# Sparse attention's compression: two positions in one product, keys and values over all 128 partitions, and two plan steps

## The diff under test

Position 2k lies on partitions 0 to 63 and position 2k+1 on 64 to 127, and one product takes both: 16 products over 128 partitions for keys and 16 for values, in place of 32 and 32 over 64 partitions. The weights are laid out to match (the same 1 MB in one transfer). VectorE writes the windows with 8 additions over 64 partitions in place of 2 over 128. The key and the value products are separate plan steps: `nsa` has 23 steps instead of 22, ScalarE and VectorE pass the extra one empty, and the weights' slot is held one step longer.

```diff
-            attend = weave([("gates", 32 * (i != 1), 1), ("nsa", 22, 1), ("core", 14, 0.7)])
+            attend = weave([("gates", 32 * (i != 1), 1), ("nsa", 23, 1), ("core", 14, 0.7)])
...
-                    nsa=[("cw", 0, 0, 1)], ...
+                    nsa=[("cw", 0, 0, 2)], ...
...
-        GP_ = at(scr + 512, 32, 15)
+        GP_ = at(scr + 512, 2, 16, 15)
...
-            CW = slot2(("cw", i, 0), 32, 64)
+            CW = slot2(("cw", i, 0), 2, 16, 64)
             yield
             pe.wait_ge(*landed2("cw", i, 0))
             pe.wait_ge(*XV[i, "gp"])
-            for k in range(32):
-                pe.matmul(bank(2)[0:64, 0:nb], CW[0:64, k, :], GP_[0:64, k, 0:nb], start=k == 0, stop=k == 31)
-            for k in range(32):
-                m = pe.matmul(bank(3)[0:nb, 64:128], GP_[64:128, k, 0:nb], CW[64:128, k, :], start=k == 0, stop=k == 31)
+            for k in range(16):
+                pe.matmul(bank(2)[0:64, 0:nb], CW[:, 0, k, :], GP_[:, 0, k, 0:nb], start=k == 0, stop=k == 15)
+            yield
+            for k in range(16):
+                m = pe.matmul(bank(3)[0:nb, 64:128], GP_[:, 1, k, 0:nb], CW[:, 1, k, :], start=k == 0, stop=k == 15)
             m.then_inc(XP.next((i, "kc")), 1)
...
-            for hf in R2:
-                e = ve.tensor_tensor(GP_[:, 16 * hf:16 * hf + 16, 0:nb], kv3[:, :, hf:hf + nb], bc(posT[:, 16 * hf:16 * hf + 16], 2, nb), ADD)
+            for kv in R2:
+                p = slice(64 * kv, 64 * kv + 64)
+                for par in R2:
+                    for hf in R2:
+                        e = ve.tensor_tensor(GP_[64 * par:64 * par + 64, kv, 8 * hf:8 * hf + 8, 0:nb], kv3[p, par::2, hf:hf + nb],
+                                             bc(posT[p, 16 * hf + par:16 * hf + 16:2], 2, nb), ADD)
             e.then_inc(XV.next((i, "gp")), 1)
+            yield
             yield
...
-        ck = [I[n][L].reshape(32, 64, 64).transpose(1, 0, 2).reshape(64, 2048)
+        ck = [I[n][L].reshape(16, 128, 64).transpose(1, 0, 2).reshape(128, 1024)
               for n in ("nsa_cmp_wk_2", "nsa_cmp_wv_2")]
-        acc["cmpw"].append(cat(ck, 0))
+        acc["cmpw"].append(cat(ck, 1))
```

More of the change, by code:

```diff
@@ L283, in build @@
                     tm=[("t", 0, 0, 3)] + [("t", n, 2 * n + 2, (7, 7, 11, 11, 13)[n - 1]) for n in range(1, 6)],
-                    nsa=[("cw", 0, 0, 1)], gates=[("g", n, 2 * n, 4 * (n // 2) + 3) for n in range(16)],
+                    nsa=[("cw", 0, 0, 2)], gates=[("g", n, 2 * n, 4 * (n // 2) + 3) for n in range(16)],
                     mix=[("b", n, 2 * n + 2, 2 * n + 3) for n in R4] + [("o", n, 12 + n, 12 + (n | 1)) for n in R4] + [("ga", 0, 19, 21)],
```

## The computation

```python
CMP_LEN, CMP_STRIDE, HEAD_DIM, S = 32, 16, 64, 256
n_cmp = (S - CMP_LEN) // CMP_STRIDE + 1               # 15
tok = jnp.arange(n_cmp)[:, None] * CMP_STRIDE + jnp.arange(CMP_LEN)[None, :]

def compress(kv, w):                                  # w: (32 * 64, 64)
    blk = kv[:, tok] + cmp_pos                        # (B, 15, 32, 64)
    return blk.reshape(B, n_cmp, CMP_LEN * Dh) @ w

kc = compress(k_cmp, cmp_wk)
vc = compress(v_cmp, cmp_wv)
# scores, softmax and output over kc, vc; beside them attention over selected blocks and a window
...
def peer_ffn(x, ...):     # behind the mix: 8 heads x 16 experts for each position
    ...
```

## The kernel as it stood

| what | value |
|---|---|
| median of 3 runs | 2912.97 us |
| profiled execution, own time | 2918.89 us |
| its span | 2917.1 us |
| mean granted TensorE clock | 0.869 |
| TensorE busy | 2371.4 us (81%) |
| VectorE / ScalarE / GpSimd busy | 1390.1 / 1310.5 / 737.8 us |
| chain that ended last | PE 50%, DMA 20%, DVE 13%, ACT 12% |

### One profiled run, no edit

How to read it: one execution, slowest core, us unless ns; L and a number is a source line. 1 busy time by engine, 2 the same in 40 slices (tenths; PEclk the granted TensorE clock), 3 DMA queues, 4 the chain that set the end, 5 groups by cost and what they waited for, 6 DMA issues and landing times.

```text
span 2917.1 us, 34012 instructions
## 1 busy us (share of the span) xinstructions
PE 2371.4 (81%) x13488; PEld 2003.1 (69%) x13488; DVE 1390.1 (48%) x3171; ACT 1310.5 (45%) x2339; POOL 737.8 (25%) x615
## 2 busy tenths in 40 slices
PE   7987998969999999878786788687698878666676
PEld 6766887856884878867665777566587766565554
DVE  3564333341001133474656764545765644676444
ACT  1551112110000220466755667764557674556665
POOL 0010112110000000232334323333322423334564
PEclk9988999989999999987777898899797988776666
DMA  6221111123433577998889999999998999999997
GB/s 257 87 89 58 59 65 58 51 101 126 163 144 139 218 271 288 395 420 347 306 348 422 403 421 383 409 408 415 396 420 355 407 366 420 401 380 351 421 421 318
DMA packets 109999, 839.34 MB, mean 288 GB/s; under 512 B 12176, under 2 KB 12432, under 8 KB 13968
## 3 DMA queue, kind: packets, MB, share of 16 engines
q0 software_dynamic: 73728, 536.90, 45.6%
q1 hardware_dynamic: 36112, 300.25, 26.2%
HBM read 836.06 MB, written 1.05 MB: 287 GB/s over the span
## 4 chain that ended last, share of the span: by engine, by line
PE 50%; DMA 20%; DVE 13%; ACT 12%; issue 3%; POOL 1%; SPq 0%; DVEq 0%; POOLq 0%; ACTq 0%
DMA mem<-in_puv,mem 19%; PE psm L431 10%; PE psm L2142 7%; PE psm L439 5%; PE psm L1712 5%; DVE mem L2186 4%; ACT mem L2160 4%; PE psm L718 3%; PE psm L2017 3%; PE psm L1247 3%; PE psm L1350 2%; PE psm L1904 2%; ACT L2155 1%; PE psm L733 1%; PE psm L435 1%
## 5 line engine op out<-in xcount | busy, mean ns | idle before, releaser
L2142 PE MATMUL psm<-mem 128*128 128x128 f32 x4096 | 706.6, 331 | 365.3 <-ACT mem L2160 364.7
L2142 PEld LDWEIGHTS psm<-mem 128*128 128x128 f32 x4096 | 587.4, 172 | 480.4 <-ACT mem L2160 464.8
L2170 POOL DMA_INDIRECT mem<-in_puv,mem x512 | 618.0, 1207 | 1111.0 <-PE psm L2142 1036.0
L2186 DVE CUSTOM_DVE_ANT_0 mem<-mem 128x1024 f32<-128x1024 f32 x512 | 624.5, 1225 | 436.2 <-DMA mem<-in_puv,mem 435.4
L2160 ACT ACTIVATE mem<-mem 128x1024 f32<-128x1024 f32 x512 | 588.8, 1150 | 16.7
L431 PE MATMUL psm<-mem 128*128 128x256 f32 (+2 forms) x1504 | 352.6, 398 | 32.6 <-DVE mem L1180 17.1
L431 PEld LDWEIGHTS psm<-mem 128*128 128x128 f32 x1504 | 293.2, 198 | 91.3 <-issue 29.5
L2155 ACT ACTIVATE mem<-mem 128x1 f32<-128x1 f32 x512 | 101.8, 199 | 457.2 <-DVE mem L2186 456.3
L1712 PE MATMUL psm<-mem 128*128 128x256 f32 x1024 | 245.4, 392 | 0.5 <-ACT mem L1426 0.5
L1712 PEld LDWEIGHTS psm<-mem 128*128 128x128 f32 x1024 | 195.9, 197 | 27.7 <-ACT mem L1426 0.9
L439 PEld LDWEIGHTS psm<-mem 128*128 128x128 f32 x1408 | 178.7, 192 | 45.2 <-issue 22.0
(11 more groups left out here) (357 smaller groups left out, 2435.5 us busy)
## 6 DMA issues: line engine op xcount, KB each, us to landing
mem<-in_w2g SPq DMA_DIRECT2D x64, 1024.0 KB, 8.9
mem<-in_w SPq DMA_DIRECT2D x18, 2048.0 KB, 8.3
mem<-in_pwq SPq DMA_DIRECT2D x32, 1024.0 KB, 11.5
mem<-in_w2f SPq DMA_DIRECT2D x28, 1024.0 KB, 10.1
mem<-in_wgu SPq DMA_DIRECT2D x11, 2048.0 KB, 7.9
mem<-in_w2t SPq DMA_DIRECT2D x20, 1024.0 KB, 11.9
mem<-in_w2b SPq DMA_DIRECT2D x16, 1024.0 KB, 10.7
mem<-in_w2o SPq DMA_DIRECT2D x16, 1024.0 KB, 9.6
```

The source lines that it names most:

```text
L2142: m = pe.matmul(bank(6 + c // 4)[:, tsl(c % 4)], GR[n % PING][:, 1024 + c * 128:1152 + c * 128], ident, is_transpose=True, start=k == 0 an ...
L2170: po.indirect_dma_start(GR[n % PING], None, A[f"puv{i // 2}"], bass.IndirectOffsetOnAxis(ap=IX[i % 2][:, k:k + 1], axis=0)).then_inc(gsem[ ...
L2186: ve.tensor_tensor_reduce(out=GR[n % PING][:, 0:1024], in0=GR[n % PING][:, 0:1024], in1=X[:, i % 2, :], scale=1.0, scalar=0.0, op0=MUL, op ...
```

## Timing with the edit

Faster: a run takes 1.3% less time than it did.

The changed kernel takes 2873.54 us (median of 4 runs, 2870.77 to 2875.68) against 2912.67 us (median of 4 runs, 2907.26 to 2915.78): a ratio of 0.9867, 95% interval 0.985 to 0.9884, 39 us less. The predicted 2897 us had 16 us of it; the direction was right, and the time lies under the range.

The account below looks back on a forecast made before the run. It took TensorE's compression to bound tile 0, and expert gathers waiting for TensorE's transposes to bound tiles 1 to 3. Savings of 6 + 11 less 1 us for additions made 16 us off 2913: 2897 us, range 2883 to 2910.

Parts of the forecast that it names:

- a record's cost hangs on columns and not on partitions: In TensorE's compression, a record's columns stay the same, so it should cost the same over 128 partitions as over 64.
- the forecast's way to a slower kernel: Compression records over 128 partitions cost twice, TensorE saves nothing, additions and order leave 2919 us; slower by over 0.3%: 0.05.
- the block falls to 6.0 us in tile 0 and 5.5 us in tile 3: TensorE's compression block halves from 12.0 us in tile 0 and 10.9 us in tile 3, as half the products remain.
- both terms of the sum: The two savings: 6 us of tile 0's chain of waits, and 11 us in tiles 1 to 3 through the gathers.
- tiles 1 to 3 give 11 us through the gathers: A shorter block starves the expert gathers less: up to 5.4 us a tile, 16 in all, put at 11 us.
- VectorE's eight additions cost 1 us: Some 1.5 us more VectorE time a tile, mostly hidden in tile 0, delaying other tiles' dot products by 1 us in all.
- the finer plan moves the time by a few us either way: The extra plan step shifts the compression's neighbours, for a few us faster or slower; not in the sum.

## Review

### Why the prediction had the direction right and missed the size

**The main cause of the measured outcome.** The change takes 39 us off because it removes two costs, of which only one was forecast: the time of half of the products, and a half-speed clock that the products had brought on. An f32 product shows in the trace as two records, so the compression was 128 records a tile and is now 64. In the kernel before, these 128 records over 64 partitions, back to back, brought TensorE's granted clock from 2.4 to 1.2 GHz in the block (from 1.00 to 0.50, with TensorE busy 7.00 of 7.00 us), and everything behind ran at half speed until it rose: in tile 3 eight records of a gate product took 3.52 us instead of 1.73. In the changed kernel the clock is at 1.00 through the compression's own products in tiles 0, 2 and 3 (in tile 2 it fell between the halves, for 3.4 us). With 128 records as before, in one step as before, but over 128 partitions, the kernel took 2891.81 us against 2912.58: 21 us with no product less. At the full clock these records cost the same over 64 partitions as over 128, and the half-speed stretches at the compression of tiles 0, 2 and 3 went from 41.0 to 3.4 us, so the clock is what gave them. With half of the records, still in one step, it took 2880.71 us, 11 us less again; with keys and values in two steps as well, 2873.54 us. The sizes depend on the order in which the parts are taken. With the products in two steps, doubling the 64 records again cost 16 us and not 11. And with half of the products left out and the rest kept over 64 partitions, the kernel took 2880.31 us, so the shorter row alone gave the clock back as well: it was at 1.00 through the compression in the same three tiles.

**That a record's cost hangs on columns and not on partitions:** right, and measured at one clock. At 1.00 the value record takes 56 ns over 64 partitions (the kernel before with only the plan step split) and 56 ns over 128. So the forecast's way to a slower kernel, twice the cost for a record over 128 partitions, is out. The median weight load of a key record went from 135 to 138 ns when its partitions doubled. This agrees with the Trainium skill, "TensorE: Matmul & The Clock Gate", section "LDWEIGHTS (loading the stationary operand)", which says that the load's time goes by the columns and not by the contraction rows.

**That the block falls to 6.0 us in tile 0 and 5.5 us in tile 3:** this is the step that failed, and both terms of the sum rest on it. It halved durations of 79 and 108 ns a record, which had been read at a clock that fell during the block; at the full clock a record is 56 to 59 ns, and the block 3.84 us in tile 0. What the slow clock cost the work behind the block was put at nothing. The sign was in the rows: with 64 moving columns a value record took 108 ns in tile 0, key records took 79 ns there and 61 in tile 3, and a stretch with the granted clock of 0.50 stood among the rows that the forecast was made from, and was read for its empty DMA alone.

**That tiles 1 to 3 give 11 us through the gathers:** the mechanism was right, and this term missed by most. By the starts of the tiles' first experts in the two traces, tiles 1 to 3 gave 11.6, 9.7 and 15.5 us, 36.8 in all, and tile 0 gave 7.7 instead of 6.0. The forecast had capped a tile at 5.4 us, half of its block. But the slow stretch was longer than the block, 17.1 us against 10.9 in tile 3, since the expert transposes and gate products behind it ran at half clock as well. In the 40 us around that block the DMA engines stood still for 8.0 us, and in the changed kernel they didn't.

**That VectorE's eight additions cost 1 us:** they take 1.5 us more in tile 3, as estimated (2.53 us for eight, where two had taken 1.04). In tile 1 TensorE waited 3.1 us for them ahead of the compression, where it had waited 1.2. What that costs the kernel can't be told from the scatter of the runs: the kernel with half of the products left out kept the two additions and took 2880.31 us; the one with pairs in one step had the eight, as many records, and took 2880.71.

**That the finer plan moves the time by a few us either way:** right. An empty step in the kernel before, for the order alone, gave 2906.54 us against 2911.45. The split of the old products gave 2894.71 us: in tiles 0, 2 and 3 the clock had risen again before the value products began (77 ns a key record in tile 0, but 56 a value record). With the pairs the kernel took 2880.71 us in one step and 2873.54 in two; their intervals overlap, so this part isn't settled.

**What stays open.** In tile 1 the clock is at 0.50 for part of the compression in every kernel run. In the changed one it had fallen 4.5 us before the block began, so something else brings it down there. Ahead of that fall TensorE was idle for part of the time (busy 2.29 of 4.00 us); whether that is the reason wasn't tried. Open too is what in the row matters besides its partitions: over 64 partitions, 64 key records alone lost the clock in tile 0 (the old products split in two steps), while 32 key and 32 value records didn't.

### What to carry to other kernels

Before a duration of TensorE is scaled, read the granted clock of its stretch. Here the work itself had brought the clock down, so with half of the records the block went to a third (12.0 to 3.84 us), and its neighbours gained too. A long row of short products over 64 partitions is a suspect even where TensorE is shown busy all the time. Laid over 128 partitions such a record cost the same here (56 ns at the full clock), and the row was half as long. Where other engines wait for TensorE to free buffers, look at the whole slow stretch (17.1 us in tile 3) and not only at the block that began it (10.9 us).

### What the runs showed of the hardware that wasn't expected

The granted clock fell to 0.50 in a stretch in which TensorE was busy 5.00 of 5.00 us, and in the last 2.3 us before the fall it had done only key records of 64 partitions with 7 moving columns (tile 0). The Trainium skill, "TensorE: Matmul & The Clock Gate", Part 1, says that "the default state is throttled, and activity releases the throttle". The busy time that the profile shows doesn't tell here when the throttle comes back: the same number of records of the same columns, in the same place, with TensorE busy 3.70 of 3.70 and 3.60 of 3.60 us, kept the clock at 1.00 in tile 0 once they filled 128 partitions. The stretches at half clock at the compression of tiles 0 to 3 lasted 13.7, 27.3, 10.2 and 17.1 us in the kernel before; with the records over 128 partitions, as many and in one step, tiles 0 and 2 had none there, tile 3 had one of 3.4 us, and tile 1, where it began 4.8 us ahead of the block, one of 17.1 us.
